# Causal zeros and sums of squared chunks moved from TensorE to GpSimd, early latents dripped, and weights requested from a list

## The chip, the cores and the metric

The kernel runs on the 8 cores of one Trainium2 chip. Each core computes 2 of the 16 sequences with the same program; the cores exchange nothing. The metric is the device time in microseconds of the slowest core. Lower is better. In the profile PE is TensorE, PEld its weight loads, DVE VectorE, ACT ScalarE, POOL GpSimd and SP SyncE.

## What is computed

Two layers of a hybrid decoder on 16 sequences of 2048 tokens, 1024 channels, with 16 meta tokens put in front (2064 positions) and dropped at the end. In short:

```python
for i in range(2):
    hn = rmsnorm(h, g_mix)
    u, c_q, c_kv, k_rope, gate_a, gate_b = split(hn @ w_in)      # 512, 256, 128, 32, 1024, 1024
    a = pool_mixer(u)           # 4 groups of 128: mean over the last 2, 4, 8, 16 positions minus u, then 128x128
    q = rmsnorm(c_q) @ w_uq     # 16 heads of 64 + 32 (rotary)
    k, v = rmsnorm(c_kv) @ w_ukv
    b = causal_softmax(q k / sqrt(96)) v
    h = h + (sigmoid(gate_a) * (a @ w_pa) + sigmoid(gate_b) * (b @ w_pb)) @ w_o
    hn = rmsnorm(h, g_ffn)
    h = h + (silu(hn @ w_gate) * (hn @ w_up)) @ w_down           # 2816 wide
out = rmsnorm(h, g_final)
```

## The kernel before, in words

**Layout.** Activations are transposed: channels on the 128 partitions, positions along the free axis. A sequence is cut into 6 blocks of 344 positions (BLK); two blocks are a span, three spans a sequence. The residual h of a span (8 chunks of 128 channels, two blocks b = 0, 1) is in SBUF in f32, nearly everything else in bf16. Weights stream from HBM as tiles of up to 128x4096 into a ring of three buffers (sb_wb), with the conversion to bf16 made by the transfer, which GpSimd's queue issues; the head projections have a ring of two of their own (sb_wa). Every matmul is recorded by one helper (MM1, L343), every ScalarE operation by another (L351), and so on, so groups are told apart by their tiles.

**Order.** A small recorder (Prog) takes each operation in program order with the buffers that it reads and writes, and turns them into semaphore waits; every engine runs its own list strictly in the order in which it was recorded. This goes for GpSimd's list too: what stands behind a waiting transfer there waits with it. Sources of work are lists of units (cost, function). weave() merges a main list (attention) and a fill list (token work) so that both get done in proportion to their costs, a "gap" unit of the fill letting main units pass for that many nanoseconds. Small pieces can be put in a background queue bg, of which bgrun() runs one or more after each unit with a cost, and flush() all.

**Stages.** first_latents(0) (L721) alone; then attention of sequence 0, layer 0 woven with first_latents(1) and the start of span 0; then three attentions, each woven with the token work of three spans; then the last three spans alone.

**Attention** (L445). For each of 16 heads, and query blocks of 512, score() (L518) makes one key tile of 128 keys by up to 512 queries in one of three PSUM banks, and ScalarE writes the exponential to one of four tiles sb_pt. values() (L541) multiplies it with V, three steps later (LA = 3, L506): step j runs the values of tile j - 3 and then the score of tile j. There are 41 tiles a head, 656 an attention. The last four of each query block touch the diagonal; to these a second matmul adds -30000 above the diagonal, from the constant sb_tri times the identity (L535 and after). The 16 last queries have one tile for all 17 key chunks. Head projections of the next head are units between the steps.

**Latents of layer 0** (L721 to L754). For each block: h is loaded, eight squares are written to sb_nx by ScalarE, eight matmuls with sb_ones add them over chunks and channels (sumsq, L636), a logarithm and an exponential give the inverse root, eight VectorE multiplies normalise to sb_nx (norm_fin, L645). sums(i + 1) is done whole, ahead of the matmuls of block i. The 16 meta positions are loaded straight into h by a strided transfer of 64-byte pieces (L659).

**Token work of a span** (body, L1001). gates: 8 tiles of 128 columns with the merge of both branches; wo_units (L862): per block 8 jobs of 8 matmuls that add to h, the square of each chunk following one job later (square_late, L630) into sb_nx; the FFN norm of block 0 starts at job b = 1, m = 1 (L879), that of block 1 within the first FFN unit, late() (L928), after one gate matmul group; ffn_units: 11 tiles; down_units: 8 tiles, 16 jobs of 22 matmuls. Then the turn (turn_units, L963): the next norm of both blocks (nrm, L990), stores and loads of h, the next span's pooling input (u_units, L762) with pool() (L787) recorded at once on VectorE, its 128x128 matmuls (a_units, L808), and in layer 0 the latents of layer 1. Each span has four norms by norm_fin, each with eight matmuls of 344 columns on sb_ones.

**Weight tiles.** wtile() (L388) records a transfer into the next buffer of the ring of three, in GpSimd's list; it waits for the matmuls that last read this buffer. As GpSimd does nothing but issue transfers, its list runs ahead of TensorE until a buffer is taken. load_wa() (L440) is in the same list, recorded after the last head that uses a buffer of sb_wa.

## Time and profile before

| | us |
|---|---|
| runs of the kernel before | 5624.58, 5045.38, 4922.98 |
| their median | 5045.38 |
| the profiled execution | 4920.01 |
| span of its slowest core (core 6) | 4918.5 |
| spans of all cores | 4894.5 to 4918.5 |
| mean granted TensorE clock, all cores | 0.968 to 0.972 |

All rows of the trace are of core 6, times counted from the span's start. The profile's page has the busy time of each engine, its groups of instructions with busy time, mean length of one and idle time before them with what ended it, and the transfers. A matmul's printed length includes its passage through the array; consecutive ones overlap, so what one occupies is read from the distance between starts.

### The profile page before, as it was taken

What the parts mean: (1) busy time and instruction counts of PE and PEld (TensorE: products, weight loads), DVE (VectorE), ACT (ScalarE), POOL (GpSimd) and SP (SyncE); (2) the same over time, 40 slices, a digit from 0 to 9 for tenths busy, and PEclk for the clock granted to TensorE, in tenths of its full rate; (3) what the DMA queues carried; (4) which work ended last, traced back from release to release, by engine and by line L of the source; (5) the groups of instructions that cost most, each with busy time, mean ns of one, the idle gap of its engine ahead of it and who ended that gap; (6) DMA issues with size and microseconds to landing.
All of it is one profiled execution on the core that took longest, in us unless ns stands there. A gap on an engine that the chain in (4) does not pass through costs nothing.

```text
span 4918.5 us, 108453 instructions; the slowest of 8 cores (4894.5 to 4918.5 us)
## 1 busy us (share of the span) xinstructions
PE 4444.1 (90%) x38386; PEld 2927.7 (60%) x38888; DVE 2175.1 (44%) x4543; ACT 2294.5 (47%) x4989; POOL 206.2 (4%) x392
## 2 busy tenths in 40 slices
PE   3677899999989979999999989899999998989998
PEld 1344556656656646656656656566666665656565
DVE  3655644254354344444444434434435434434343
ACT  3567755454455455455455445444545543122221
POOL 0000000000000000000000000000000000000000
PEclk8899999999999999999999999999999999999999
DMA  5210254655554554554554464455455456576655
GB/s 133 69 48 25 57 97 94 102 125 100 97 127 90 97 126 96 102 130 93 106 133 88 93 135 87 96 97 127 88 98 122 82 108 142 111 146 116 149 105 103
DMA packets 157562, 508.66 MB, mean 103 GB/s; under 512 B 20592, under 2 KB 98544, under 8 KB 131312
## 3 DMA queue, kind: packets, MB, share of 16 engines
q0 software_dynamic: 56640, 348.51, 40.0%
q1 hardware_dynamic: 98320, 153.05, 9.6%
q8 instruction: 328, 5.37, 0.5%
q14 instruction: 194, 1.59, 0.1%
q10 hardware_dynamic: 2080, 0.13, 0.0%
HBM read 782.64 MB, written 67.50 MB: 173 GB/s over the span
## 4 chain that ended last, share of the span: by engine, by line
PE 80%; DVE 8%; ACT 5%; issue 4%; DMA 2%; DVEq 0%; ACTq 0%; POOL 0%; SPq 0%; POOLq 0%
PE ps L343 80%; ACT sb_pt L351 2%; DMA sb_wb<-wst 1%; DVE sb_nx L357 1%; DVE sb_zb L361 1%; DVE sb_h L357 1%; ACT L351 1%; ACT sb_nx L351 1%; ACT sb_sg L351 1%; DMA sb_h<-metaT 1%; DVE sb_qh L378 1%; ACT sb_rstd L351 1%; DVE sb_qh L354 1%; DVE sb_hn L357 0%; DVE sb_act L357 0%
## 5 line engine op out<-in xcount | busy, mean ns | idle before, releaser
L343 PE MATMUL ps<-sb_hn,sb_wb 128*128 128x344 bf16 x12288 | 2015.0, 313 | 111.9 <-DVE sb_sg L357 28.2
L351 ACT ACTIVATE sb_pt<-ps 128x512 bf16<-128x512 f32 (+4 forms) x2624 | 1299.4, 530 | 881.8 <-PE ps L343 869.9
L343 PEld LDWEIGHTS ps<-sb_hn,sb_wb 128*128 128x128 bf16 x12288 | 1185.3, 99 | 730.8 <-issue 137.6
L343 PE MATMUL ps<-sb_act,sb_wb 128*128 128x344 bf16 x6528 | 1030.3, 309 | 18.2 <-DVE sb_h L357 12.1
L343 PEld LDWEIGHTS ps<-sb_act,sb_wb 128*128 128x128 bf16 x6528 | 628.4, 98 | 338.4 <-issue 25.8
L343 PEld LDWEIGHTS ps<-sb_vh,sb_pt 128*128 128x128 bf16 x9792 | 584.5, 98 | 372.5 <-issue 180.9
L343 PE MATMUL ps<-sb_vh,sb_pt 128*128 128x65 bf16 x9792 | 733.3, 194 | 74.9 <-ACT sb_pt L351 58.6
L343 PE MATMUL ps<-sb_qh,sb_kh 128*128 128x16 bf16 (+4 forms) x3261 | 780.1, 289 | 1.1 <-issue 1.1
L357 DVE SCALAR_TENSOR_TENSOR sb_sg<-sb_sg,ps 128x344 f32<-128x344 f32 x528 | 270.7, 513 | 725.3 <-ACT sb_sg L351 678.0
L351 ACT ACTIVATE sb_sg<-ps 128x344 f32<-128x344 f32 x576 | 263.4, 457 | 604.0 <-PE ps L343 593.9
L357 DVE SCALAR_TENSOR_TENSOR sb_h<-ps,sb_h 128x344 f32<-128x344 f32 x384 | 197.4, 515 | 666.3 <-PE ps L343 665.5
L357 DVE SCALAR_TENSOR_TENSOR sb_eab<-sb_eab,ps 128x344 f32<-128x344 f32 x384 | 196.5, 512 | 461.9 <-PE ps L343 231.3
L384 POOL DMA_DIRECT2D sb_wb<-wst x368 | 195.1, 530 | 3806.7 <-PE ps L343 3805.5
L351 ACT ACTIVATE sb_eab<-ps 128x344 f32<-128x344 f32 x384 | 175.0, 457 | 355.2 <-PE ps L343 211.4
L354 DVE TENSOR_TENSOR sb_act<-sb_sg,ps 128x344 bf16<-128x344 f32 x528 | 269.9, 511 | 157.5 <-PE ps L343 137.3
L351 ACT ACTIVATE sb_nx<-sb_h 128x344 bf16<-128x344 f32 x480 | 225.6, 488 | 217.5 <-DVE sb_h L357 212.7
L343 PEld LDWEIGHTS ps<-sb_qh,sb_kh 128*128 128x128 bf16 x3648 | 283.3, 97 | 18.6 <-issue 0.8
L343 PE MATMUL ps<-sb_bx,sb_wb 128*128 128x344 bf16 x1536 | 255.0, 309 | 4.0 <-DMA sb_bx<-bS 2.3
L343 PE MATMUL ps<-sb_tri,sb_ident 128*128 128x128 bf16 (+1 forms) x1088 | 238.1, 219 | 4.6 <-issue 0.2
L378 DVE CAST sb_qh<-ps 64x512 bf16<-64x512 f32 (+1 forms) x320 | 183.9, 575 | 98.7 <-PE ps L343 97.0
L354 DVE TENSOR_TENSOR sb_qh<-ps,sb_rope 64x512 bf16<-64x512 f32 (+1 forms) x320 | 189.1, 591 | 34.1 <-DVE sb_qh L378 0.9
L343 PEld LDWEIGHTS ps<-sb_bx,sb_wb 128*128 128x128 bf16 x1536 | 147.8, 98 | 79.5 <-issue 6.6
(64 smaller groups left out, 2524.8 us busy)
## 6 DMA issues: line engine op xcount, KB each, us to landing
sb_wb<-wst POOLq DMA_DIRECT2D x176, 1024.0 KB, 8.9
sb_wb<-wst POOLq DMA_DIRECT2D x96, 896.0 KB, 8.0
sb_wb<-wst POOLq DMA_DIRECT2D x96, 704.0 KB, 7.1
sb_h<-xT SPq DMA_DIRECT2D x20, 1376.0 KB, 9.4
nS<-sb_nx SPq DMA_DIRECT2D x24, 688.0 KB, 3.7
sb_hn<-nS SPq DMA_DIRECT2D x24, 688.0 KB, 4.7
sb_bx<-bS SPq DMA_DIRECT2D x24, 688.0 KB, 9.2
hS<-sb_h SPq DMA_DIRECT2D x12, 1376.0 KB, 10.3
```

Of the source, the lines that this page charges most:

```text
L343: return P.op("pe", lambda e: e.matmul(out, lhsT, rhs, start=start, stop=stop), reads, writes, inc)
L351: return P.op("act", lambda e: e.activation(out=out, in_=in_, func=func, **kw), reads, writes)
L354: return P.op("dve", lambda e: e.tensor_tensor(out=out, in0=in0, in1=in1, op=op), reads, writes)
L357: return P.op("dve", lambda e: e.scalar_tensor_tensor(out=out, in0=in0, scalar=scalar, in1=in1, op0=op0, op1=op1), reads, writes)
L361: return P.op("dve", lambda e: e.tensor_tensor_scan(out, in0, in1, initial, op0, op1), reads, writes)
L378: return P.op("dve", lambda e: e.tensor_copy(out=out, in_=in_), reads, writes)
L384: return P.dma(eng, lambda e: e.dma_start(out=out, in_=in_), sem, reads, writes, beside)
```

## The change

- **Causal zeros.** The mask matmuls, sb_tri and its load go. After the exponential, GpSimd's affine_select writes zeros below the first visible query of each key in the first 128 columns (the last 16 columns of the last tile) of sb_pt, in place. The values then wait for GpSimd.
- **Sums of squares.** In the token work the square of chunk m goes in f32 to a slot of sb_zb, GpSimd adds it to the block's running sum, and the last add writes bf16 to chunk 0 of sb_nx; sumsq gets one matmul in place of eight. The latents of layer 0 keep eight.
- **Weights.** The order of all tiles is a list; a call of wtile also records the requests of the following two, as far as their buffers are done with at that place. Where two tiles are in use at once, keep = 1 tells so. The second latent tile and the first pooling tile are requested at the start.
- **Latents of layer 0.** Squares of block i + 1 are single units, with gaps of 450 between, spread over the units of block i; the sum follows after those; the multiplies, the store and the next load go to bg, with a gap of 2500 and a flush ahead of the next block.
- **Turn.** pool() is split in two pieces that go to bg; the last square is recorded before the second u unit, and the norms stand after the second and third u units; the FFN norm of block 0 starts at m = 2. The cost given to a norm falls to that of one matmul.
- **Meta tokens.** Loaded once, contiguous, into a tile of their own, and copied into h by VectorE.

The diff, cut to its core:

```diff
+        def CAUSAL(ap, w, buf):
+            return P.op("pool", lambda e: e.affine_select(out=ap, in_=ap, pattern=[[1, w]], compare_op=ALU.is_ge, fill=0.0,
+                                                          base=0, channel_multiplier=-1), [buf], [buf])
+        def PADD(out, in0, in1, reads, writes):
+            return P.op("pool", lambda e: e.tensor_tensor(out=out, in0=in0, in1=in1, op=ALU.add), reads, writes)
...
-        def wtile(idx, n):
-            i = wctr[0] % 3
-            wctr[0] += 1
-            DMA("pool", WB[i][:, :n], wst[idx, :, :n], wsem[i], (), [wbB[i]])
-            return WB[i], wbB[i]
+        def wtile(idx, n, keep=0):
+            t = wtaken[0]
+            wtaken[0] += 1
+            wdone[0] = t - keep
+            while wissued[0] < min(len(worder), wdone[0] + 3):
+                j = wissued[0]
+                wissued[0] += 1
+                i, (jx, jn) = j % 3, worder[j]
+                DMA("pool", WB[i][:, :jn], wst[jx, :, :jn], wsem[i], (), [wbB[i]])
+            return WB[t % 3], wbB[t % 3]
...
-                    MM1(ps[:, 256:272], ident[:, :], tri[:, 0:16], False, True, [cst["tri"], cst["ident"]], [psb])
...
-                    if diag:
-                        MM1(ps[:, :128], ident[:, :], tri[:, 0:128], False, True, [cst["tri"], cst["ident"]], [psb])
                 ACT(pt[:, :ncol], ps[:, :ncol], AF.Exp, [psb], [ptB], scale=SM_SCALE)
+                if mw:
+                    CAUSAL(pt[:, m0:m0 + mw], mw, ptB)
...
+        def square_add(b, m):
+            j = 2 + b if m == 0 else m % 2
+            ACT(zb[:, j, :], h[:, b, m, :], AF.Square, [hB[b][m]], [zbB[j]])
+            if m == KC - 1:
+                PADD(nx[:, b, 0, :], zb[:, 2 + b, :], zb[:, j, :], [zbB[2 + b], zbB[j]], [nxB[b][0]])
+            elif m:
+                PADD(zb[:, 2 + b, :], zb[:, 2 + b, :], zb[:, j, :], [zbB[2 + b], zbB[j]], [zbB[2 + b]])
...
-        def sumsq(b):
+        def sumsq(b, n):
-            mm_group(PS[x][:, :BLK], [(ones[:, :], nx[:, b, m, :]) for m in range(KC)], nxB[b] + [cst["ones"]], PSB[x])
+            mm_group(PS[x][:, :BLK], [(ones[:, :], nx[:, b, m, :]) for m in range(n)], nxB[b][:n] + [cst["ones"]], PSB[x])
...
-                for m in range(KC):
-                    square(b, m)
-                for f in norm_fin(b, 0, SM_GMIX, nx, nxB):
-                    f()
-                store_hn(s, 0, i)
-                if i + 2 < NB:
-                    load_h(s, 0, i + 2)
+                bg.extend(norm_fin(b, 0, SM_GMIX, nx, nxB, KC))
+            def squares(i):
+                out = []
+                for m in range(KC):
+                    out += [(0.0, lambda m=m: square(i % 2, m)), ("gap", 450.0)]
+                return out + [(mm_ns(KC, BLK), lambda: sums(i))]
...
+                units += [("gap", 2500.0), (0.0, flush)]
...
-            nrm = [(mm_ns(KC, BLK), lambda b=b: norm(b)) for b in range(2)]
+            nrm = [(mm_ns(1, BLK), lambda b=b: norm(b)) for b in range(2)]
-            out = u[:2] + nrm + u[2:] + [(0.0, flush)]
+            out = u[:2] + [(0.0, lambda: square_late(None, None))] + u[2:3] + nrm[:1] + u[3:4] + nrm[1:] + u[4:] + [(0.0, flush)]
```

## Rows read from the trace of the kernel before

**Rows 1.** Page, first part: busy us, share of the span, instructions of each engine

```profile
PE 4444.1 (90%) x38386; PEld 2927.7 (60%) x38888; DVE 2175.1 (44%) x4543; ACT 2294.5 (47%) x4989; POOL 206.2 (4%) x392
```

**Rows 2.** Four stretches: us; busy us of PE, PEld, DVE, ACT, POOL; granted clock; DMA share; GB/s

```profile
0.00:150.00 150.00, 55.71 (x258) 29.48 (x259) 56.86 (x120) 47.22 (x110) 5.02 (x12) 0.84 0.51 133
150.00:650.00 500.00, 391.51 (x4530) 237.74 (x4610) 294.03 (x637) 344.29 (x760) 4.25 (x8) 0.93 0.19 49
650.00:4070.00 3420.00, 3216.76 (x28295) 2147.91 (x28715) 1483.43 (x3113) 1705.82 (x3716) 151.39 (x286) 0.98 0.52 105
4070.00:4918.00 848.00, 780.13 (x5306) 512.59 (x5305) 340.75 (x675) 197.19 (x404) 45.50 (x86) 0.97 0.62 123
```

**Rows 3.** Waits of TensorE from 150 to 650 us: total, times, longest

```profile
PE ps L343 <- ACT sb_pt L351: 33.0, 64, 3.9
PE ps L343 <- ACT sb_nx L351: 23.7, 6, 4.4
PE ps L343 <- DVE sb_qh L354: 23.3, 20, 5.1
```

**Rows 4.** Waits: TensorE's from 650 to 4070 us, then GpSimd's queue over the span

```profile
PE ps L343 <- DMA sb_wb<-wst: 30.0, 5, 8.9
PE ps L343 <- ACT sb_pt L351: 26.5, 38, 2.1
...
POOL sb_wa L384 <- PE ps L343: 866.6, 14, 246.8
```

**Rows 5.** Groups of instructions, shapes apart: the matmuls concerned

```profile
L343 PE MATMUL ps<-sb_tri,sb_ident 128*128 128x128 bf16 x1024 | 227.3, 222 | 4.6 <-issue 0.2
...
L343 PE MATMUL ps<-sb_nx,sb_ones 128*128 128x344 bf16 x480 | 90.0, 336 | 84.7 <-ACT sb_nx L351 82.0 <-ACT sb_rstd L351 2.0 <-issue 0.2
```

**Rows 6.** Timeline of the interleaved stage: start us, us, engine, operation, count

```profile
766.79 0.22 PE L343 MATMUL ps<-sb_tri,sb_ident 128*128 128x128 bf16 x1
...
766.85 0.39 PE L343 MATMUL ps<-sb_ident,sb_bp 128*128 128x128 bf16 x4
...
767.07 1.33 PE L343 MATMUL ps<-sb_hn,sb_wb 128*128 128x344 bf16 x8
```

**Rows 7.** Timeline of the first attention: exponentials back to back

```profile
281.18 8.88 ACT L351 ACTIVATE sb_pt<-ps 128x512 bf16<-128x512 f32 x18
...
284.13 0.28 PE L343 MATMUL ps<-sb_vh,sb_pt 128*128 128x65 bf16 x4 [0.32 <-ACT sb_pt L351]
```

**Rows 8.** A turn of the last stage: 20 us of it, and two lines of its timeline

```profile
4350.00:4370.00 20.00, 8.04 (x37) 3.75 (x38) 18.17 (x35) 2.74 (x6) 0.53 (x1) 0.77 0.69 189
...
4344.71 4.68 PE L343 MATMUL ps<-sb_hn,sb_wb 128*128 128x344 bf16 x31
...
4366.34 2.38 PE L343 MATMUL ps<-sb_act,sb_poolw 128*128 128x344 bf16 x5 [6.04 <-DVE sb_act L364]
```

**Rows 9.** Groups, shapes apart: the nearest prices for GpSimd's work

```profile
L357 DVE SCALAR_TENSOR_TENSOR sb_h<-ps,sb_h 128x344 f32<-128x344 f32 x384 | 197.4, 515 | 666.3 <-PE ps L343 665.5
...
L384 POOL DMA_DIRECT2D sb_wb<-wst x368 | 195.1, 530 | 3806.7 <-PE ps L343 3805.5 <-POOLq L214 0.9 <-issue 0.2
...
L354 DVE TENSOR_TENSOR sb_bp<-ps,sb_rc 128x256 bf16<-128x256 f32 x256 | 108.8, 425 | 27.7 <-DVE sb_rc L370 1.4
...
L361 DVE TENSOR_TENSOR_SCAN sb_zb<-sb_act,sb_wsl 128x688 f32<-128x688 bf16 x48 | 79.1, 1648 | 46.3 <-ACT sb_act L351 39.5 <-ACT sb_kh L351 6.6
...
L214 POOL MEMSET const-bfloat16-1.0<- 128x1 bf16 x1 | 0.1, 103 | 0.0
```

**Rows 10.** Timeline at the longest wait for a weight

```profile
1778.57 2.45 PE L343 MATMUL ps<-sb_nx,sb_wb 128*128 128x344 bf16 x8 [8.91 <-DMA sb_wb<-wst]
```

**Rows 11.** Longest kind of wait in the opening, and two block sums there

```profile
PE ps L343 <- ACT sb_nx L351: 55.5, 6, 37.2
...
71.24 0.73 PE L343 MATMUL ps<-sb_sqq,sb_ones 128*128 128x344 bf16 x2 [4.24 <-ACT sb_sqq L351]
...
91.65 0.73 PE L343 MATMUL ps<-sb_sqq,sb_ones 128*128 128x344 bf16 x2 [4.24 <-ACT sb_sqq L351]
```

107 lines of the change are left out of this document (63 added, 44 removed).

## The prediction, made before the change was run

> **What bounds the kernel now.** I read the page's shares first: TensorE is busy 4444.1 of 4918.5 us and GpSimd, which only issues transfers, 206.2 [rows 1]. A busy share is no bound by itself, so next comes the table by stretch [rows 2]. It shows four regimes. The opening (0 to 150 us) has TensorE busy 55.7 us of 150, at a granted clock of 0.84: a chain of dependent norms. From 150 to 650 us the first attention runs against the second sequence's latents; TensorE is idle 108.5 us and ScalarE busy 344 of 500, so neither fills the time. From 650 to 4070 us (three attentions, each woven with three spans of token work) TensorE is busy 3216.8 of 3420: here a removed matmul is removed time. The last 848 us (token work alone) have 780.1 busy. Then I read TensorE's waits by stretch. In the first attention they are exponentials 33.0 us, squares (sb_nx) 23.7, head projections on VectorE (sb_qh) 23.3 [rows 3]. In the woven stage weight tiles cost 30.0 us in 5 waits, exponentials 26.5 [rows 4].
>
> The profiled execution took 4920.0 us, 1.5 more than its span. The sum is made against that. The median given, 5045.4, is of three runs between 4923.0 and 5624.6; the profiled run agrees with the lowest of them, and I forecast a run like these two, not the higher ones.
>
> **Part by part.**
>
> *Mask matmuls.* 1024 of 128 columns go [rows 5], and 64 of 16 (16 heads x 4 attentions). Their printed length, 222 ns, is latency. What one occupies is the distance to the next start: 766.79 to 766.85, and four transposes of the same shape take 0.39 us where one takes 0.22, so (0.39 - 0.22)/3 = 0.056 us each [rows 6]. The narrow ones I take at 0.04, between nothing and 0.056. All: 1024 x 0.056 + 64 x 0.04 = 60 us. Three quarters lie where TensorE is the bound: -44 us. The first attention's quarter, 15 us, I credit with nothing: its exponentials run back to back, 18 in 8.88 us, and TensorE waits for them [rows 7].
> The Trainium skill (TensorE: Matmul & The Clock Gate, Back-to-back issue gap) gives about 81 ns per matmul of 128 columns when each brings its own weights, against 56 isolated. By 81 the 768 of the woven stage would give back 62 us, not 43. The trace's 56 decides, since those transposes do change weights each time.
>
> *Sums of squares.* 48 norms in the token work fall from 8 matmuls to 1; the 12 in the latents of layer 0 keep 8. That is 336 matmuls. 31 matmuls of 344 columns in a row take 4.68 us [rows 8] and eight take 1.33 [rows 6], so (4.68 - 1.33)/23 = 0.146 each, 49 us in all. The 12 first FFN norms sit in the middle of w_o: credited, 12. In the 12 second FFN norms the matmuls go but the GpSimd add stands before the sum, and what follows (logarithm, exponential, tanh) waits for it: nothing. The 24 at the turns precede VectorE's longest stretch, 18.17 us busy of 20 [rows 8]: half of 24.5, 12. Together -24; bounds 0 and -49.
>
> *Adds on GpSimd.* 336 adds of 128x344 f32. No row shows one. VectorE's like operation takes 0.515, its 688-column scan 1.65 [rows 9]; those are my ends and I take 0.9. They are issued one job apart (8 matmuls, 1.17 us, in w_o; 22 in down), so throughput suffices; only the last add before a sum is late: 0.9 against the 1.02 that the seven matmuls gave back. +2 us; bounds -6 and +20.
> The skill (GPSIMD Engine Reference, Elementwise — side-by-side cycle accounting) measures a two-input add at 1.96 times VectorE's time, which would be 1.01 us; no run here shows it. It advises VectorE for such work, and against this change.
>
> *Causal zeros on GpSimd.* 1088 now stand between exponential and value matmuls. Nearest rows: GpSimd's memset 0.10 us, VectorE's 128x256 multiply 0.425, the scan 1.65 [rows 9]. I take c = 0.3 with the hand-over. The look-ahead is three steps. In the woven stage a step takes 3420/(3 x 656) = 1.74 us, so about 5 us stand between score and value: mostly hidden, +10 for 816 tiles, some of them behind a weight transfer's 0.53 us issue or an add. In the first attention the third-next score waits behind the values, on three score banks, with exponentials back to back. Followed through a group of four diagonal tiles, ScalarE runs dry by 0.3 us at c = 0.3 and about 4c - 1.3 for large c. 64 groups: +20. Bounds: 0 (all hidden) and, at c = 0.75, 64 x 1.7 = 109.
>
> *Weights from a fixed list.* Before, a load of sb_wa in GpSimd's queue waits for TensorE (866.6 us over 14 waits [rows 4]) and holds back weight tiles behind it. TensorE then waits, 30.0 us in 5 places, the longest 8.91, after which eight matmuls take 2.45 us [rows 10] instead of 1.33 [rows 6]: the clock had fallen to its lower level, 1.2 GHz. Afterwards the next two tiles are always asked for ahead. -33 with 3 us for the clock. In exchange FFN tiles 2 and 3 are asked for only after w_o, some four jobs later: +3 in the last stage, where nothing else covers; bounds 0 and +25. The waits on TensorE that GpSimd now makes for a buffer have only later zeros and adds behind them, which need later matmuls anyway.
>
> *Latents of the second sequence, dripped.* Eight squares in one go and eight multiplies in one go become single steps with gaps. The 23.7 us of waits for squares should go, and half of the 23.3 for projections [rows 3]; I count 30 of these 35, since ScalarE's work is unchanged. Bounds 0 and -56 (both whole, and 9 of clock).
>
> *The opening, same code without cover.* A block there takes 91.65 - 71.24 = 20.4 us [rows 11]. Now the sum of block i+1 comes after all matmuls of block i, and its normalisation (eight multiplies of about 0.5 us [rows 9]) stands bare before the next block; but the early squares are gone from the chain. Followed through it comes to 19.6 a block, and the last block ends some 10 us later. The meta tokens' load no longer ends the first wait (37.2 us [rows 11]), whose other bytes stay. +5; bounds -20 and +15.
>
> *Pooling in the background queue.* VectorE's work at a turn is the same and binds there [rows 8]; ScalarE's copies no longer wait for it. -5; bounds 0 and -20. *Shared path to memory*, if GpSimd and VectorE slow each other: +5; bounds 0 and +30.
>
> Sum: -44 - 24 + 2 + 10 + 20 - 33 + 3 - 30 + 5 - 5 + 5 = **-91 us**: 4920 - 91 = **4829 us**, 1.8% faster.
>
> **The rivals.**
>
> *Full credit (B).* Everything removed counts: masks 60, sums 49, weights 33, both burst waits with their clock 56, pooling 5 = 203; less about 13 for zeros and opening: 4730. For it: TensorE is busy 94% of the woven stage. Against: the first attention is paced by exponentials, the turns by VectorE.
>
> *The first attention keeps its time (C).* Dripping helps nothing there since ScalarE has the same work (+30), and the zeros, waiting in turn, cost 30 more in all: 4829 + 60 = 4889. For it: back-to-back exponentials [rows 7]. Against: the waits of rows 3 are real bursts, up to 5.1 us.
>
> *GpSimd sets the pace of diagonals (A), slower than before.* At c = 1.0, queueing behind adds (0.9) and transfer issues (0.53) included, four tiles need 4.0 us. First attention: 2.7 x 64 = 173. Woven stage: a diagonal group lasts some 3.6 us (my estimate, half of four average steps), so 0.3 x 192 = 58. Against the 30 already in: +201, so 5030 us. It decides from c of about 0.75, where 64 x 1.7 + 10 eats the 121 us gained without zeros. For it: no row shows such an operation, and the queue is in order. Against: 128 columns of 16 bits are little work.
>
> **How the numbers follow.** Forecast 0.46 (4790 to 4865), B 0.18, C 0.26, A 0.10. About 2%, or 98 us, is what a measurement can tell from no change: the line is at 4822. The forecast's own range lies about half on either side, 0.24 and 0.22. Faster: 0.18 + 0.24 = 0.42; within 2%: 0.22 + 0.26 = 0.48; slower: 0.10. The range leaves out A and half of B: 4735 to 4925.
>
> **What would show it.** No matmul reads sb_tri; 144 matmuls of sb_ones with sb_nx are left in place of 480. TensorE's waits for weights near 0. TensorE busy about 85 to 100 us less. The stretch to 650 us ends 10 to 20 us earlier. GpSimd's zeros near 0.3 us and adds near 0.9. The forecast is wrong if the zeros take over 0.7, if a new wait of values on GpSimd exceeds 60 us, if the first projections of the attention start later than 160 us, or if VectorE's normalisations take a tenth longer than before.

## The result, and the profile after

The changed kernel takes 4913.91 us (median of 20 runs) against 4926.55 for the kernel before (20 runs beside it); the ratio of the two is 0.9973, with a 95% interval of 0.9962 to 0.9983. That is 0.3% faster where 1.8% was forecast. The profiled execution's slowest core has a span of 4901.1 us (4918.5 before). Both kernels have executions in which a die runs at a lower clock; ratios and stage times below leave such executions and such dies out.

The page's shares and the table by stretch, kernel after (columns as in [rows 1] and [rows 2]):

```profile
PE 4420.1 (90%) x37464; PEld 2863.3 (58%) x37464; DVE 2198.2 (45%) x4547; ACT 2297.5 (47%) x4989; POOL 871.2 (18%) x1815
```

```profile
0.00:150.00 150.00, 54.79 (x235) 27.32 (x236) 50.81 (x107) 39.76 (x95) 5.04 (x12) 0.78 0.50 121
150.00:650.00 500.00, 397.44 (x4176) 230.44 (x4175) 295.46 (x633) 337.31 (x746) 83.01 (x269) 0.87 0.20 49
650.00:4070.00 3420.00, 3210.12 (x28012) 2108.35 (x28010) 1511.99 (x3151) 1736.21 (x3773) 660.10 (x1364) 0.98 0.54 106
4070.00:4900.00 830.00, 757.77 (x5048) 497.22 (x5046) 339.90 (x656) 184.22 (x376) 123.07 (x170) 0.96 0.64 123
```

TensorE lost 1424 instructions (by its weight loads, 38888 to 37464), about 109 us of work by the forecast's own prices, but its busy time fell by 24 us only, and its granted clock is lower than in [rows 2] in three of the four stretches. In the third both rows round to 0.98; averaged over slices of 20 us from 680 to 4040 us it is .985 to .986 in the kernel before (cores 3, 5 and 7) and .977 to .981 in the kernel after (all cores). GpSimd's new work, by group (line, operation, shapes, count | busy us, mean ns | idle before it and who ended it), then a group of VectorE's:

```profile
L377 POOL TENSOR_SCALAR_AFFINE_SELECT sb_pt<-sb_pt 128x128 bf16<-128x128 bf16 x1024 | 334.9, 333 | 1929.1 <-ACT sb_pt L349 1870.7 <-ACT sb_kh L349 50.3 <-ACT sb_zb L349 0.3
L381 POOL TENSOR_TENSOR sb_zb<-sb_zb 128x344 f32<-128x344 f32 x288 | 268.0, 931 | 314.9 <-ACT sb_zb L349 309.9 <-POOL sb_zb L381 0.8 <-ACT sb_vh L349 0.5
...
L355 DVE SCALAR_TENSOR_TENSOR sb_hn<-sb_h,sb_smalls,sb_rstd 128x344 bf16<-128x344 f32 x192 | 119.0, 649 | 25.2 <-ACT sb_rstd L349 25.0
```

A zero takes 0.33 us and an add 0.93, as priced (0.3 and 0.9). VectorE's feed-forward normalisation went from 569 to 649 ns, 14% longer: the forecast had named a tenth as a sign against it. The other normalisations kept their length (sb_nx: 570 ns before, 573 after). TensorE's waits from 150 to 650 us, to be read against [rows 3], then from 650 to 4070 us, against [rows 4] (total, times, longest):

```profile
PE ps L341 <- POOL sb_pt L377: 31.1, 59, 2.0
PE ps L341 <- ACT sb_pt L349: 17.5, 29, 2.7
PE ps L341 <- DVE sb_qh L352: 12.2, 12, 1.7
```

```profile
PE ps L341 <- DVE sb_qh L352: 46.0, 29, 9.0
PE ps L341 <- POOL sb_pt L377: 41.1, 49, 6.0
PE ps L341 <- POOL sb_nx L381: 24.1, 9, 3.2
PE ps L341 <- ACT sb_pt L349: 21.3, 15, 5.1
```

The reader is to see two things. In the first attention the waits that dripping was to remove are gone or halved (squares 23.7, projections 23.3 to 12.2), and a new one of 31.1 us in 59 pieces, about one for each of the 64 groups of four diagonal tiles, has come. In the woven stage of the weights' 30.0 us 5.3 are left, and waits for GpSimd of 41.1 and 24.1 stand there instead.

To compare many kernels I use three stretches instead of fixed windows. The load of sb_bx on SP is issued when an attention has ended, so it marks the stages. On core 7 the first such line of the timeline is, in the kernel before, after, and with the masks of the first attention back on TensorE (an experiment below):

```profile
650.58 1.29 SPq L384 DMA_DIRECT2D sb_bx<-bS  x2
```

```profile
663.68 3.38 SPq L390 DMA_DIRECT2D sb_bx<-bS  x2
```

```profile
637.86 1.30 SPq L392 DMA_DIRECT2D sb_bx<-bS  x2
```

From such lines I take medians over the cores. "First" is the time at which the first attention ends, "woven" from there to the end of the fourth, "last" the remainder.

| kernel | ratio to before [95%] | first | woven | last |
|---|---|---|---|---|
| before | 1 | 651 | 3426 | 828 |
| after | 0.9973 [0.9962, 0.9983] | 667 | 3395 | 831 |
| masks_by_matmul | 0.9892 [0.9818, 0.9966] | 640 | 3393 | 828 |
| sums_by_matmul | 0.9902 [0.9843, 0.9962] | 660 | 3363 | 830 |
| masks_matmul_first | 0.9902 [0.9860, 0.9944] | 638 | 3394 | 832 |
| second_score_first | 0.9967 [0.9953, 0.9982] | 668 | 3398 | 831 |
| sums_and_first_masks | 0.9840 [0.9823, 0.9858] | 640 | 3363 | 829 |
| adds_on_vector | 0.9924 [0.9903, 0.9946] | 661 | 3383 | 828 |
| adds_unread | 0.9934 [0.9917, 0.9952] | 660 | 3377 | 836 |
| masks_and_sums_back | 0.9870 [0.9823, 0.9917] | 638 | 3389 | 826 |
| own_requests | 1.3305 [1.3221, 1.3390] | | | |
| reordered | 0.9788 [0.9760, 0.9815] | 638 | 3346 | 826 |
| sum_filled | 0.9991 [0.9980, 1.0002] | 663 | 3404 | 839 |
| own_requests_plain | 0.9926 [0.9911, 0.9941] | 632 | 3405 | 826 |
| meta_by_transfer | 0.9852 [0.9807, 0.9897] | 640 | 3353 | 829 |
| order_only | 0.9815 [0.9801, 0.9830] | 639 | 3354 | 826 |
| pooling_at_once | none given | 641 | 3392 | 824 |
| reordered_one_tile | 0.9793 [0.9776, 0.9810] | 632 | 3346 | 824 |
| turn_order_before | none given | 640 | 3402 | 825 |

For pooling_at_once and turn_order_before there is no ratio, and no stages were measured for own_requests.

The woven stage repeats within some 3 us between dies; the first, in kernels with zeros on GpSimd and otherwise the same code there, scatters from 660 to 668. So the change lost 16 us up to the first attention's end, won 31 in the woven stage and lost 3 in the last. Together 12 us, as the medians of all runs have it (13).

### The profile page after: what moved, and what is told of

The parts are those of the page before. It is cut to its first block, busy times and chain, and to the rows that moved or that the text cites. A ratio compares the mean times of both kernels' runs of the same rounds, so it can differ in the third digit from the quotient of the medians.

```text
span 4901.1 us, 110969 instructions; the slowest of 8 cores (4878.3 to 4901.1 us)
## 1 busy us (share of the span) xinstructions
PE 4420.1 (90%) x37464; PEld 2863.3 (58%) x37464; DVE 2198.2 (45%) x4547; ACT 2297.5 (47%) x4989; POOL 871.2 (18%) x1815
## 4 chain that ended last, share of the span: by engine, by line
PE 80%; DVE 7%; ACT 5%; issue 4%; DMA 2%; POOL 1%; ACTq 0%; DVEq 0%; SPq 0%; POOLq 0%
PE ps L341 80%; ACT sb_pt L349 2%; DVE sb_nx L355 2%; DVE sb_zb L359 1%; POOL sb_pt L377 1%; DMA sb_smalls<-smalls 1%; DVE sb_h L355 1%; DVE sb_hn L355 1%; ACT sb_sg L349 1%; ACT L349 1%; ACT sb_rstd L349 1%; DVE sb_qh L384 1%; DMA sb_wb<-wst 1%; DMA sb_bx<-bS 0%; DVE sb_qh L352 0%
## 5 line engine op out<-in xcount | busy, mean ns | idle before, releaser
L341 PEld LDWEIGHTS ps<-sb_hn,sb_wb 128*128 128x128 bf16 x12288 | 1198.8, 99 | 714.0 <-issue 109.8
L341 PE MATMUL ps<-sb_qh,sb_kh 128*128 128x512 bf16 (+4 forms) x3648 | 927.3, 302 | 0.2
L341 PE MATMUL ps<-sb_vh,sb_pt 128*128 128x65 bf16 x9792 | 736.4, 196 | 122.2 <-POOL sb_pt L377 72.1
L377 POOL TENSOR_SCALAR_AFFINE_SELECT sb_pt<-sb_pt 128x128 bf16<-128x128 bf16 (+1 forms) x1088 | 349.0, 326 | 1988.6 <-ACT sb_pt L349 1930.2
L381 POOL TENSOR_TENSOR sb_zb<-sb_zb 128x344 f32<-128x344 f32 x288 | 268.0, 931 | 314.9 <-ACT sb_zb L349 309.9
L349 ACT ACTIVATE sb_zb<-sb_h 128x344 f32<-128x344 f32 x384 | 187.9, 489 | 219.7 <-DVE sb_h L355 214.4
```

Of the source, the lines that this page charges most:

```text
L341: return P.op("pe", lambda e: e.matmul(out, lhsT, rhs, start=start, stop=stop), reads, writes, inc)
L349: return P.op("act", lambda e: e.activation(out=out, in_=in_, func=func, **kw), reads, writes)
L377: return P.op("pool", lambda e: e.affine_select(out=ap, in_=ap, pattern=[[1, w]], compare_op=ALU.is_ge, fill=0.0, base=0, channel_multipli ...
L381: return P.op("pool", lambda e: e.tensor_tensor(out=out, in0=in0, in1=in1, op=ALU.add), reads, writes)
```

## The experiments

All edits are against the kernel after, unless one is named.

### GpSimd's two tasks, undone one by one

masks_by_matmul: zeros back to mask matmuls everywhere.

```diff
+                    if dm:
+                        MM1(ps[:, :128], ident[:, :], tri[:, 0:128], False, True, [cst["tri"], cst["ident"]], [psb])
...
-                if mw:
+                if mw and not mm:
```

> The changed kernel with the causal zeros given back to mask matmuls; all else as changed. Theory S (the zeros' gain went into values waiting for GpSimd): TensorE's 72.1 us of waits for sb_pt on GpSimd go, its work grows by 60 us, and the time stays within 0.5% of the changed kernel (4890 to 4935), with a granted clock back near 0.97. Rival P (the zeros are worth most of their 60 us, and the gain was lost elsewhere): 4955 or more. Rival H (the zeros do harm): 4885 or less.

sums_by_matmul: squares into sb_nx and eight matmuls for each sum.

```diff
-                square_add(*sqd.pop(0))
+                square(*sqd.pop(0))
...
-        def norm_fin(b, l, gcol, dst, dstB, n=1):
+        def norm_fin(b, l, gcol, dst, dstB, n=KC):
```

> The changed kernel with eight matmuls for every sum of squares and no adds on GpSimd; zeros stay on GpSimd. Theory S: the 336 matmuls (49 us) are given back where TensorE was idle or waited 26.5 us for the last add, so the time moves by 10 us or less either way (4900 to 4925). Rival P: the adds are worth over 30 us, so 4945 or more. Rival H: the adds do harm by the queue, 4890 or less.

masks_matmul_first: the first edit in the first attention alone.

```diff
+            mm = (s, l) == (0, 0)
```

> The changed kernel with mask matmuls in the first attention alone. Theory K (in the first attention, where TensorE is not the bound, the missing matmuls lower its clock and the zeros wait): the first attention ends 12 to 20 us earlier than in the changed kernel, its granted clock from 200 to 350 us is above 0.9, and the time is 4894 to 4902. Rival (that stage is longer for its latents): it ends within 4 us of the changed kernel's, 4910 to 4918.

Each of the three came out at 0.989 to 0.990: both moves to GpSimd cost more than they gave (rival H in the first two; in the third the first attention ends 29 us earlier, more than theory K's 12 to 20). The first and the third agree in every stage (638 and 640, 3394 and 3393), so the whole loss by the zeros lies in the first attention, and beside the adds the zeros of the woven stage gave nothing. The second wins 32 us in the woven stage. With the eight matmuls the norms also get back their old cost in weave(), and with the masks the tiles theirs, so the units are merged a little differently; no run takes this apart.

sums_and_first_masks: the last two edits together; masks_and_sums_back: sums and all masks back, so that GpSimd only issues transfers (that edit is the first two together).

> The kernel after with the sums back to eight matmuls everywhere and the masks back to matmuls in the first attention alone; GpSimd keeps the zeros of the three woven attentions. Nothing is left out. Theory 1 (two separate losses: the first attention, and the adds in the woven stage): both gains add up, the first attention ends about 26 us and the woven stage is about 35 us shorter than in the kernel after, ratio to before 0.9973 - 2 x 0.0071 = 0.983, about 4843 us. Theory 2 (one shared loss, whichever part is undone removes it, as each of the three kernels so far came out at 0.990): 0.990, about 4875 us.

> The kernel after with sums and masks back to matmuls everywhere: GpSimd does nothing but the weight requests, and what is left of the change is the fixed list, the dripped steps of the opening and the pooling in the background. Nothing is left out. My sum credited the zeros of the woven stage with -44 + 10 = -34 us: if that holds, this kernel is slower than sums_and_first_masks by 34 us, ratio to before 0.984 + 0.007 = 0.991. Theory Z (the zeros of the woven stage give back there what the matmuls took, as masks_by_matmul's woven stage, 3401.3 us on core 7, against the kernel after's, 3401.4): within 10 us of sums_and_first_masks, 0.983 to 0.986. The first attention ends at 638 to 643 us either way.

The two losses add up: 0.984, as theory 1 said. And without adds on the same queue the zeros of the woven stage do gain: 3389 us with the mask matmuls, 3363 with zeros, 26 us against the 34 that I had forecast and the 0 of theory Z. The adds alone cost 4 (3389 to 3393), but on top of the zeros 32 (3363 to 3395). The gain of one depends on the other's absence.

### Why the first attention lost 20 to 29 us

The loss is 27 to 29 us against the kernel after (667 to 640 and 638), and 20 between sums_by_matmul and sums_and_first_masks (660 to 640).

second_score_first: the granted clock had fallen in this stage, so an idle matmul fills the place of each mask's.

```diff
+                    if (s, l) == (0, 0) and mw:
+                        MM1(ps[:, :128], KhT[bf][:, k0:k0 + 128], QhT[bf][:, q0 + c0:q0 + c0 + 128], True, True,
+                            [KnB[bf][ki // 4], KrB[bf], QB_[bf][qb]], [psb], False)
```

> The kernel after, zeros still on GpSimd everywhere, but in the first attention each diagonal tile gets one more TensorE matmul of 128 columns (the square's scores are computed twice, the second result stands), 256 more matmuls, as many columns as the mask matmuls had. Nothing is left out. Theory K (the first attention lost time because the shorter TensorE work lowered the granted clock): the clock of the first attention goes back to about .90/.95, the attention's end comes near that of masks_matmul_first, 15 to 26 us earlier than in the kernel after, ratio to before 0.990 to 0.993. Theory W (it lost time because the values wait for the zeros): the matmuls add up to 256 x 0.056 = 14 us of work and give nothing back, attention's end the same to 14 us later, ratio 0.997 to 1.000.

The stretch 150 to 650 us of core 7, in the kernel after, with the second score, and with mask matmuls (columns as in [rows 2]):

```profile
150.00:650.00 500.00, 390.30 (x4215) 227.14 (x4216) 297.19 (x637) 340.80 (x754) 83.52 (x271) 0.92 0.17 49
```

```profile
150.00:650.00 500.00, 396.53 (x4464) 236.98 (x4464) 296.41 (x636) 341.03 (x752) 83.70 (x269) 0.93 0.20 48
```

```profile
150.00:650.00 500.00, 408.34 (x4704) 243.00 (x4705) 309.24 (x668) 352.37 (x783) 4.24 (x8) 0.94 0.20 54
```

Theory W holds: 256 more matmuls change nothing, since they fit into the waits (for zeros 27.6 us instead of 32.9 on core 7), and win nothing back (668 us). Core 7 alone would be a weak test, as its clock hardly moved. On cores 4 and 5 it was 0.76 from 200 to 350 us in the kernel after and 0.92 with the second score, and their first attention ends at 668 and 671 us in the one, at 669 and 668 in the other. ScalarE did 752 to 754 operations in the 500 us beside zeros and 783 without them. I read this from the order of the lists, no trace shows it by itself: the exponentials come later because the third-next score waits behind values that wait for a zero. A mask by matmul hands over at the exponential; the zero adds one more engine to a loop that was already tight.

### Why the adds lost 32 us

adds_on_vector: the same adds, on VectorE. adds_unread: sums by eight matmuls, and GpSimd's adds made all the same, without a reader.

```diff
-            return P.op("pool", lambda e: e.tensor_tensor(out=out, in0=in0, in1=in1, op=ALU.add), reads, writes)
+            return TT(out, in0, in1, ALU.add, reads, writes)
```

```diff
-                square_add(*sqd.pop(0))
+                square(*sqd[0])
+                idle_add(*sqd.pop(0))
```

> The kernel after with its 336 adds of squares issued on VectorE in place of GpSimd; the zeros stay on GpSimd. Nothing is left out. Theory L (an add costs because GpSimd needs 0.9 us for it, last in the chain ahead of a norm, and because VectorE's own work runs at half speed beside it): an add takes 0.35 to 0.5 us on VectorE, nothing is slowed beside it, and the woven stage comes within 10 us of that with sums by matmul, ratio 0.989 to 0.993. Rival V (VectorE has no room: 336 x 0.45 = 150 us more work, 45% becomes 48%, in a queue in which the scores' and feed-forward's results stand): 0.998 to 1.010. If GpSimd's part made no difference at all and only the length of the chain matters: 0.997 as after.

> The kernel of sums_by_matmul (sums by eight matmuls, zeros on GpSimd) in which GpSimd still makes 336 adds of 344 f32 columns, one after each square, into a buffer nobody reads for the norm. Nothing is left out. Theory C (the adds harm by sharing with VectorE and by standing in GpSimd's queue ahead of zeros): most of the loss comes back though the norms don't wait for an add, ratio from 0.990 to 0.996 to 1.000, and normalisations and other two-operand VectorE work 10% longer than without. Theory T (they harm as the last link ahead of the one sum matmul): the ratio stays at 0.989 to 0.992. In between: both.

Neither theory alone. Moving the adds to VectorE (0.51 us each there) wins 11 of the 32, where theory L had at least 22. Making them on GpSimd with no reader costs 14: that is what GpSimd's work costs beside zeros and beside VectorE. The other 18 come with the sum's being one matmul behind a chain of adds instead of eight that start one by one.

The 11 and the 14 needn't be the same microseconds. Only 9 of the stage's 36 sums wait for their last add, one in each span, at the second feed-forward norm, 23.9 us in all on core 7; with the adds on VectorE these nine waits are 11.7 us, and the difference is about the gain. In each of the nine places two weight requests, together 1.1 us, stand in GpSimd's queue just ahead of the last add (the rows at 1541.65 us, further below, show one). So up to some 10 of the 32 us may be the place of these requests. No run moved them while the adds were on GpSimd: that rival is untested.

engines_alone prices the sharing. The model is left out; GpSimd's and VectorE's operations run alone and in pairs.

```diff
+        for d_, p_ in [([], zeros(16)), (norms(24), []), (norms(24), zeros(16)), (resid(24), zeros(16)), (copies(48), zeros(16)),
+                       (casts(24), zeros(16)), ([], adds(16)), (norms(24), adds(16)), (resid(24), adds(16)), (copies(48), adds(16))]:
```

> All of the model is left out. Ten stretches, each on idle engines: 24 normalisations on VectorE alone; 16 zeros of 128x128 on GpSimd beside nothing, in turn beside 24 normalisations (two operands from SBUF), 24 residual updates (one from PSUM), 48 bf16 copies within SBUF, 24 copies from PSUM; 16 adds of 128x344 f32 beside nothing, normalisations, residual updates, copies. Theory L (GpSimd is locked out while VectorE reads two operands from SBUF): a zero takes near 0.30 us alone and over 1 us beside back-to-back normalisations, and stays below 0.35 beside residual updates. Rival (the long zeros of the changed kernel, 4.94 us for three, are a mere queue of the profile): 0.30 us everywhere within a tenth.

Its timeline on core 3 (start us, us for all, engine, operation, count); the pairs that start together ran side by side:

```profile
25.81 3.96 POOL L1095 TENSOR_SCALAR_AFFINE_SELECT sb_pt<-sb_pt 128x128 bf16<-128x128 bf16 x16 [25.12 <-DVE sb_halo L387]
...
32.29 11.79 DVE L355 SCALAR_TENSOR_TENSOR sb_hn<-sb_h,sb_smalls,sb_rstd 128x344 bf16<-128x344 f32 x24
...
44.44 12.36 DVE L355 SCALAR_TENSOR_TENSOR sb_hn<-sb_h,sb_smalls,sb_rstd 128x344 bf16<-128x344 f32 x24
44.47 8.07 POOL L1095 TENSOR_SCALAR_AFFINE_SELECT sb_pt<-sb_pt 128x128 bf16<-128x128 bf16 x16 [14.70 <-DVE sb_halo L387]
...
57.17 10.24 DVE L355 SCALAR_TENSOR_TENSOR sb_h<-ps,sb_h 128x344 f32<-128x344 f32 x24
57.19 3.96 POOL L1095 TENSOR_SCALAR_AFFINE_SELECT sb_pt<-sb_pt 128x128 bf16<-128x128 bf16 x16 [4.66 <-DVE sb_halo L387]
...
87.96 13.87 POOL L381 TENSOR_TENSOR sb_zb<-sb_zb 128x344 f32<-128x344 f32 x16 [6.67 <-DVE sb_halo L387]
...
102.21 22.31 DVE L355 SCALAR_TENSOR_TENSOR sb_hn<-sb_h,sb_smalls,sb_rstd 128x344 bf16<-128x344 f32 x24
102.24 18.01 POOL L381 TENSOR_TENSOR sb_zb<-sb_zb 128x344 f32<-128x344 f32 x16 [0.40 <-DVE sb_halo L387]
...
124.96 10.24 DVE L355 SCALAR_TENSOR_TENSOR sb_h<-ps,sb_h 128x344 f32<-128x344 f32 x24
124.99 13.94 POOL L381 TENSOR_TENSOR sb_zb<-sb_zb 128x344 f32<-128x344 f32 x16 [4.75 <-DVE sb_halo L387]
```

A zero costs 0.25 us alone and 0.50 beside normalisations, which read two tiles of SBUF (theory L had over 1 us, its rival 0.30 everywhere: neither); an add 0.87 alone and 1.13 there, and 24 normalisations take 22.31 us instead of 11.79. Beside residual updates, with one operand in PSUM, zeros and adds take what they take alone, and the updates 10.24 us beside either. In the kernel after the same is seen where a burst of normalisations meets GpSimd: zeros of 0.57 us, adds of 1.16, two normalisations 1.32 us:

```profile
783.01 1.32 DVE L355 SCALAR_TENSOR_TENSOR sb_hn<-sb_h,sb_smalls,sb_rstd 128x344 bf16<-128x344 f32 x2
...
783.40 0.57 POOL L377 TENSOR_SCALAR_AFFINE_SELECT sb_pt<-sb_pt 128x128 bf16<-128x128 bf16 x1
783.94 1.16 POOL L381 TENSOR_TENSOR sb_zb<-sb_zb 128x344 f32<-128x344 f32 x1
```

The Trainium skill (SBUF — State Buffer, Who interferes with whom) says that a VectorE operation with two inputs in SBUF contends with a GpSimd instruction that reads SBUF, and that one with at most one such input, outside the 2-port perf modes, doesn't. These runs agree. It also calls what the two share an exclusive lock. Here zeros took twice their time while the 24 normalisations beside them took 5% more, which is less than if the two had taken turns.

sum_filled: matmuls on constants ahead of each single sum matmul, to tell the wait from the clock that falls with it.

```diff
+            if n == 1:
+                for i in range(19):
+                    MM1(PS[x][:, :128], ones[:, :], ident[:, :], True, True, [cst["ones"], cst["ident"]] if i == 0 else (),
+                        [PSB[x]] if i == 0 else (), False)
```

> The kernel after, everything on GpSimd as it is, but each one-matmul sum of squares is preceded by 19 matmuls of 128 columns on constants, whose result is overwritten; they need nothing but the sum's bank, so they run while TensorE would wait for GpSimd's last add. Nothing is left out. Medians of the undisturbed die so far, stage from the end of the first attention to the end of the last one (woven stage): kernel after 3394, sums_by_matmul 3363; mean granted clock there on core 7 .977 against .987. Theory P (a pause of TensorE costs itself and then a stretch at a lower granted clock, and the pause is what matters): filling the pauses raises the clock to about .985 and the woven stage comes to 3370 to 3385. Theory A (the adds' waits are paid once; fillers only add work where nothing waited): 36 x 19 x 0.056 = 38 us of work, a part of it in the waits (24 us of them are for GpSimd's adds), woven stage 3395 to 3420.

The stretches around two turns on core 7, kernel after and then sums_by_matmul (granted clock third from the end):

```profile
1700.00:1820.00 120.00, 95.49 (x860) 60.54 (x861) 50.20 (x111) 64.15 (x144) 27.48 (x56) 0.89 0.52 119
2880.00:2980.00 100.00, 82.61 (x724) 50.55 (x723) 52.14 (x110) 60.31 (x132) 18.09 (x39) 0.88 0.61 143
```

```profile
1700.00:1820.00 120.00, 96.77 (x885) 60.20 (x884) 57.43 (x123) 67.34 (x148) 15.42 (x41) 0.94 0.53 129
2880.00:2980.00 100.00, 86.45 (x775) 54.03 (x774) 53.40 (x110) 60.24 (x133) 13.62 (x37) 0.95 0.56 141
```

Averaged over slices of 20 us from 680 to 4040 us, the clock is .979 in the kernel after, .988 with the sums by matmul and .984 with the fillers (means of cores 4 to 7; of core 7 alone .977, .987 and .984). So part of theory P is right: filling the pauses brings back half a per cent of clock, some 17 us of the stage by my estimate, and on core 7 the waits for the last add fell from 23.9 to 13.0 us. But the 38 us of fillers cost more than both, and the stage came to 3404, inside theory A's range.

The pause and the clock are one bill. Of the 32 us lost, the clock between .988 and .979 is some 29 by my estimate (0.85% of 3395), while 37 us more of idle TensorE (3340 - 3143.6 against 3340 - 3180.6 busy, core 7 from 700 to 4040 us) cancel the 37 us of matmul work saved (36 sums of 7 matmuls, 0.146 each).

The same count tells where the added 28 us lie when zeros and adds share the stage; it is an estimate from cores 4 to 7, with the waits of core 7. Adds alone (masks_and_sums_back to masks_by_matmul): 37 us of matmuls saved, 22 us of waits for the last add, and some 13 us for the clock, from .987 to .983; about nothing is left, and 4 us were measured. Beside zeros (sums_by_matmul to the kernel after): the same 37 saved, 24 for the last add, 29 for the clock, and 10 more for values that wait for zeros (26.7 us to 36.8); 26 are left of the 32 measured. So the clock and the waits for zeros make most of the difference. The adds in GpSimd's queue don't lengthen these last waits: with the unread adds they are 23.9 us, with the adds on VectorE 36.2. They come with the form of the sum; why, stays open.

### The list of weights

own_requests: sums_and_first_masks with each tile requested where it is wanted. own_requests_plain: the same edit in masks_and_sums_back.

```diff
-            while wissued[0] < min(len(worder), wdone[0] + 3):
...
+            DMA("pool", WB[t % 3][:, :n], wst[idx, :, :n], wsem[t % 3], (), [wbB[t % 3]])
```

> sums_and_first_masks with each weight tile requested when the work that wants it is reached, as in the kernel before, in place of the fixed list. Nothing is left out. My sum priced the list at -33 + 3 = -30 us: ratio to before 0.984 + 0.006 = 0.990, and waits of TensorE for weight tiles of about 30 us in the stage from 650 us on. Rival N (the list moves requests but the waits it removes come back for another reason, as at the turn at 1770 us, where the wait for the copy of the meta tokens took the place of the weight's): 0.984 to 0.986, and the 9 us at that turn are the same.

> masks_and_sums_back with each weight tile requested where the work that wants it is reached, as in the kernel before, in place of the fixed list; GpSimd has no other work here. Nothing is left out. In own_requests (zeros on GpSimd) this took 1700 us, since a request stood behind the zeros in GpSimd's queue. Theory Q (the queue was the cause): here the requests run ahead as in the kernel before, and what is lost is what my sum priced the list at, about 30 us, nearly all in the woven stage (3388 becomes 3410 to 3425, the difference to the kernel before), waits for weight tiles 20 to 30 us. Rival: the list is worth under 10 us when GpSimd has no other work, the woven stage stays at 3385 to 3400.

With zeros on GpSimd the old way of asking costs 33%. TensorE's waits on core 7, in an execution of 6738.74 us (those that the ratio rests on took 6533 to 6615), and a place in the timelines of GpSimd and TensorE:

```profile
PE ps L343 <- DMA sb_wb<-wst: 1297.4, 189, 14.5
```

```profile
1026.99 0.20 POOL L379 TENSOR_SCALAR_AFFINE_SELECT sb_pt<-sb_pt 128x16 bf16<-128x16 bf16 x1 [1.39 <-ACT sb_pt L351]
1027.50 0.55 POOL L392 DMA_DIRECT2D sb_wb<-wst  x1 [0.31 <-issue]
```

```profile
1035.96 2.45 PE L343 MATMUL ps<-sb_hn,sb_wb 128*128 128x344 bf16 x8 [8.22 <-DMA sb_wb<-wst]
```

The request at 1027.50 us stands behind the zero at 1026.99 in the same queue, and the matmuls that need the tile wait 8.22 us; there are 189 such waits. Before the change nothing else was in that queue, so requests ran ahead by themselves up to the free buffers; that look-ahead was nowhere written down, and the first zero takes it away. The fixed list is the condition for the zeros, not a gain beside them. With an idle GpSimd (own_requests_plain) the list is worth 16 to 17 us in the woven stage (3405 to 3389) and costs 6 in the opening (632 to 638): 10 to 11 us, where I had 30. TensorE waits 9.2 us for weights there (core 7), not the 20 to 30 expected.

reordered_one_tile, below, confirms the opening's part.

### The order of things

meta_by_transfer, order_only and reordered (both): sums_and_first_masks with the meta tokens by a DMA again, with three places in another order, and with both.

```diff
-                    CPY(h[:, b, :, 0:NM], meta[:, :].rearrange("p (c t) -> p c t", c=KC), [cst["meta"]], hB[b])
+                        DMA("sp", h[:, b, :, 0:NM], metaT.rearrange("p (c t) -> p c t", c=KC), msem, (), hB[b])
```

```diff
-                if b == 1 and m == 2:
+                if b == 1 and m == 3:
+                    wask(wdone[0] + 1)
+                if b == 1 and m == 1:
...
-            out.append((0.0, lambda: (start(0), start(1), flush())))
+            out.append((0.0, lambda: (square_late(None, None), start(0), start(1), flush())))
```

> sums_and_first_masks with three more edits: the meta tokens come by a DMA on SP again (save for the first block of the opening), the feed-forward norm of block 0 starts one output column tile earlier, as before the change, and the last square of a block stands ahead of the weight requests, which are made as soon as each tile of a pair is done. Nothing is left out. If the waits seen in the kernel after at these places are true losses: 9 us at the turn at 1770 us, 9 us of later normalised values in the last stage (19.7 against 10.8), together 15 to 25 us faster, ratio to before 0.979 to 0.981. If they only hide other waits: 0.983 to 0.985.

> sums_and_first_masks with the meta tokens brought by a DMA on SP, as before the change, save for the first block of the opening. Nothing is left out. If the wait of 9 us at the turn at 1770 us is the copy's own: woven stage 3363 becomes 3350 to 3356, all in its first third (1137 becomes 1125 to 1130). If another wait stands behind it: 3360 to 3366.

> sums_and_first_masks with the norm of block 0 one output column tile earlier, the last square ahead of the weight requests, and a request for the next weight tile as soon as each tile of a pair is done. Nothing is left out. reordered had a woven stage of 3346, 17 us under sums_and_first_masks. If that was the meta copy's 9 us and the rest the order's, this one shows 3352 to 3358 in the woven stage and 826 in the last one.

What gave the first idea is in the kernel after's timeline, at the place of the weight wait of [rows 10]:

```profile
1771.77 0.23 DVE L384 COPY sb_h<-sb_meta 128x128 f32<-128x128 f32 x1 [10.46 <-DMA hS<-sb_h]
...
1773.15 2.45 PE L341 MATMUL ps<-sb_hn,sb_wb 128*128 128x344 bf16 x8 [9.05 <-DVE sb_qh L352]
```

The copy of the meta tokens waits 10.46 us on VectorE for a store to have read the buffer; a head projection's turn (sb_qh) stands behind it, and TensorE waits 9.05 us. With the transfer on SP again, the longest wait for sb_qh is 2.7 us (core 3; 9.8 in order_only, which keeps the copy). And for the second, the last add of a block stands behind two transfer issues, then, in the last stage, the values normalised one tile later:

```profile
1541.65 1.10 POOL L390 DMA_DIRECT2D sb_wb<-wst  x2
1542.76 0.93 POOL L381 TENSOR_TENSOR sb_nx<-sb_zb 128x344 bf16<-128x344 f32 x1
1543.94 0.31 PE L341 MATMUL ps<-sb_nx,sb_ones 128*128 128x344 bf16 x1 [3.17 <-POOL sb_nx L381]
...
4164.23 1.02 PE L341 MATMUL ps<-sb_hn,sb_wb 128*128 128x344 bf16 x3 [5.31 <-DVE sb_hn L355]
```

Both ideas pay, and they nearly add up: the transfer wins 10 us in the woven stage, the order 9 there and 3 in the last, both together 17 and 3. But order_only has its sums by matmul, so no add stands behind the requests in it. What it prices is the last square recorded earlier, the norm one tile earlier and the next tile asked for sooner; the requests ahead of the last add, in the rows above, are the untested rival named before. reordered has the lowest ratio of the study, 0.9788: 2.1% faster than the kernel before and 1.9% than the one after.

reordered_one_tile: one weight tile at the very start instead of three.

```diff
-            while wissued[0] < min(len(worder), wdone[0] + 3):
+            while wissued[0] < min(len(worder), wdone[0] + (3 if wtaken[0] > 1 else 1)):
```

> reordered with only one weight tile requested at the very start in place of three; from the second tile on the list holds. Nothing is left out. own_requests_plain stored its first normalised block at 42.5 us where the kernels with the list stored it at 47.7, and its first attention ended 4 to 7 us earlier. If the two early tiles (shared transfer time at the start) are the cause, the first attention ends at 632 to 635 us in place of 638, ratio to before 0.977 to 0.978. If they aren't: 638, 0.979.

The first attention ends at 632, as expected (638 before it). The ratio, 0.9793, doesn't show the 6 us beside reordered's 0.9788; their intervals overlap.

pooling_at_once and turn_order_before: masks_and_sums_back with the pooling's steps issued at once, and with the turn's old order.

```diff
-                bg.append(rest)
+                rest()
```

```diff
-            out = u[:2] + [(0.0, lambda: square_late(None, None))] + u[2:3] + nrm[:1] + u[3:4] + nrm[1:] + u[4:] + [(0.0, flush)]
+            out = u[:2] + nrm + u[2:] + [(0.0, flush)]
```

> masks_and_sums_back with the pooling's scan and the steps behind it issued at once when a channel group's columns are there, as before the change, in place of one by one from the background list. Nothing is left out. Without the list, masks_and_sums_back's woven stage is 3405 us where the kernel before has 3425.5: 20 us that neither list nor GpSimd explains. My sum gave the pooling 5. If the pooling is most of these 20: woven stage 3400 to 3408, ratio to before 0.989 to 0.991. If the 5 hold: 3391 to 3396, ratio 0.987 to 0.989, and the rest is the turn's order, left open.

> masks_and_sums_back with the turn between two spans in its old order: both norms' sums directly behind the first pooled projection group, the last squares issued there and not one step ahead, in place of the spread order of the change (last squares first, then a group, the norm of block 0, a group, the norm of block 1). Nothing is left out. If the order at the turn makes the 17 us of the woven stage that list, pooling and GpSimd leave unexplained: woven stage 3388.5 becomes 3402 to 3408, about 1.4 us at each of 12 turns. If it makes nothing: 3386 to 3391, and the rest stays open.

The pooling is worth 3 us in the woven stage and 3 before it (the last stage is 2 us shorter without it), the new order at the turn 13: both as one of the two expectations said. With the list's 17 that makes 33 of the 37 us between before (3426) and masks_and_sums_back (3389). The account isn't closed by it: the copy of the meta tokens and the later norm are in masks_and_sums_back too, and beside zeros they cost 10 and up to 9. If they cost as much here, some 20 us of gain have no name yet.

## Why the prediction was wrong, step by step

The direction was right and the size was not: 91 us forecast, 17 in the profiled spans. By its terms, measured as differences of the stages above:

| term of the sum | forecast | measured | from |
|---|---|---|---|
| masks and zeros, woven stage | -44 +10 | -26 alone, +2 beside the adds | sums_and_first_masks, masks_and_sums_back, masks_by_matmul |
| sums, late adds, shared path | -24 +2 +5 | +4 alone, +32 beside the zeros | masks_by_matmul, sums_by_matmul |
| zeros, first attention | +20 | +20 to +29 | masks_matmul_first, sums_and_first_masks |
| weights from the list | -33 +3 | -17 and +6 | own_requests_plain |
| dripped latents, opening | -30 +5 | -19, with the pooling's 3 | own_requests_plain against before |
| pooling in the background | -5 | -3 and -3, +2 in the last stage | pooling_at_once |
| order at the turn | not priced | -13 | turn_order_before |
| copy of the meta tokens, mid-run | not priced | +10 | meta_by_transfer |
| norm one tile later, requests ahead of the last square | 0 | +9 and +3 | order_only |

*The step that failed is "sums of squares" with "adds on GpSimd".* The add's price was right (0.9 for 0.93), and so was the place: only the last add is late. Wrong was the bill: I set the add's 0.9 us against the 1.02 that the seven matmuls gave back, +2 in all, with a bound of +20, as if nothing stood between the last square and the sum but the add. At the second feed-forward norm, which the sum had at nothing, two weight requests stand ahead of that add, and its nine waits alone are 24.1 us. Nor had the sum a term for the clock: eight matmuls start with the first square and fill TensorE's time, one matmul behind a chain leaves a pause, and the clock of the stage fell from .988 to .979, about half of which came back when the pauses were filled. And the adds slow zeros and normalisations beside them (14 us with no reader). The upper bounds of the three terms (0, +20, +30) held the 32 together; the values taken inside them (-24, +2, +5) did not, and nothing in the sum let one depend on the other.

*The zeros.* The price c = 0.3 held, and the chain through a diagonal group gave nearly the right size for the first attention (20 for 20 to 29). In the woven stage my -34 holds for zeros alone (-26), not beside the adds' form of the sum (+2). "Some of them behind an add" isn't the reason: with unread adds in the same queue TensorE waits 23.9 us for zeros, with sums by matmul 26.7, and with the sum behind a chain 36 to 39.

*The weights.* Waits fell from 30.0 us to 5.3 in 2 pieces over the span, as said. The 33 us were credited at the place of the waits, but at the turn at 1778 us the wait of 8.91 only changed its name: VectorE's copy of the meta tokens was late there by as much. The forecast had moved that copy only in the opening and had not asked what stands ahead of it and behind it on VectorE in the middle of the run.

*The signs that it named.* No mask matmul and 144 sum matmuls: right. Zeros 0.33 and adds 0.93: right. First projections at 157.4 us, under the 160: right. TensorE busy 85 to 100 us less: 24. The mean clock fell from .970 to .960, which is some 45 us of busy time by my estimate; the rest of the difference is open. The stretch to 650 us earlier: 16 us later. A new wait of values on GpSimd over 60 us: 72.1 over the span. Normalisations a tenth longer: the feed-forward ones 14%, the others not. The last two were among the stated signs of a wrong forecast.

*The rivals.* A (GpSimd sets the pace, from c = 0.75) fell with c = 0.33. C (first attention keeps its time, 4889) came nearest, but for another reason: dripping did help (-19), the zeros took 20 to 29 there, and the greater part of the missing time was in the woven stage. B's full credit was nowhere.

## What to carry to other kernels

Work moved off a busy engine is credited only if its last instruction comes no later than before: count when the waiting matmul can start, with all that stands ahead of that last instruction in its queue, not what the moved work takes, and add the clock that a pause costs. Before giving an idle issuing queue its first compute instruction, ask what ran ahead on it for free; write down the requests' order first (without it the same zeros cost 33% here). Two moves to one queue are not two sums: undo each alone and both together before keeping either, and keep the reorderings apart, which here were worth as much as the moves (13, 10 and 12 us).

## What the hardware showed beyond expectation

- Contention goes by the operands' place and both sides pay unequally: beside normalisations with two SBUF operands a zero went from 0.25 to 0.50 us and the 24 normalisations from 11.79 us to 12.36; beside adds the normalisations went to 22.31 and an add from 0.87 to 1.13. Beside updates with one operand in PSUM neither zeros nor adds slowed.
- 48 copies of 128x344 bf16 within SBUF took 9.16 us beside 16 zeros (4.13) and 19.10 beside 16 adds (14.04):

```profile
67.78 9.16 DVE L384 COPY sb_nx<-sb_hn 128x344 bf16<-128x344 bf16 x48
...
139.29 19.10 DVE L384 COPY sb_nx<-sb_hn 128x344 bf16<-128x344 bf16 x48
```

- GpSimd's two-input add of 344 f32 columns takes 0.87 us alone and VectorE's 0.51, a ratio of 1.7; the Trainium skill (GPSIMD Engine Reference, Elementwise — side-by-side cycle accounting) has 1.96 at 2048 columns, by which it would be an estimated 1.0 us.
- A removed matmul can leave TensorE's busy time nearly as it was: 109 us of work went by the forecast's prices, 24 us of busy time, with the mean clock from .97 to .96.
